# First mixer's scale and shift spread by TensorE instead of read back from memory; a new load order and a new placing of the adaLN slices

## The chip, the cores and the metric

One core of one Trainium2 chip. The metric is the device time of one execution in microseconds (us); lower is better. Times are given as the median of several runs, with the lowest and the highest.

## The reference, cut to what matters

The function is one inference step of a two-layer decoder trunk on 512 prompt tokens (one sequence, `D_MODEL` = 1024) and 8 sample tokens (eight sequences, one token each, with a paged cache of 2048 past positions). All data is float32. Layer 0 mixes tokens by multi-head latent attention (MLA), layer 1 by a causal pooling mixer; each is followed by PEER, a channel mixer that gathers 128 single-neuron experts per token.

```python
def rmsnorm(x, g):                     # x * rsqrt(mean(x*x) + EPS) * g
def modulate(h, shift, scale):
    return h * (1 + scale[:, None, :]) + shift[:, None, :]
def adaln(c, w, b):                    # c: one row per sequence, w: 1024 x 6144
    return jnp.split(jax.nn.silu(c) @ w + b, 6, axis=-1)

for l in range(DEPTH):
    sp = adaln(c_prompt, w_ada[l], b_ada[l])     # 1 row: shift, scale, gate, shift, scale, gate
    ss = adaln(c_sample, w_ada[l], b_ada[l])     # 8 rows
    hp = modulate(rmsnorm(xp, norm_mix[l]), sp[0], sp[1])
    hs = modulate(rmsnorm(xs, norm_mix[l]), ss[0], ss[1])
    ...   # MLA (l = 0) or pooling (l = 1) of hp, hs -> mp, ms
    xp = xp + sp[2][:, None, :] * mp
    xs = xs + ss[2][:, None, :] * ms
    ...   # the same with sp[3:6], ss[3:6] around PEER
```

MLA projects h by `w_mla_in` (1024 x 704) to a query latent (384), a key/value latent (256) and a rotary key (64), projects the query latent by `w_uq` (384 x 1536) and the key/value latent by `w_uk` and `w_uv` (256 x 1024 each), normalises and rotates per head, and attends. So nothing of the first mixer can start before shift and scale of layer 0, which are the first 2048 of the 6144 columns of `w_ada[0]`.

## The kernel before, in words

**Three stretches.** First the adaLN rows of both layers are computed while their 50 MB of weights stream in, with the projections of the first token tiles between them; then the attention of the prompt; then, for most of the time, the expert turns of PEER, in which GpSimd issues the gathers of expert rows, VectorE takes dot products and TensorE sums. The change touches the first stretch.

**The adaLN slices.** The 2 x 6144 columns are cut into 8 units of 1536 columns (`UNIT`), and each unit into 9 slices (`NSLICE`): eight of 128 weight rows by 1536 columns (768 KB) and one with the bias row. Slice n goes by a DMA of the SP queue into one of four slots of `ring` (`ADA_SLOTS`); the load of slice n waits on `ada_used`, until slice n-4 has been used. TensorE (line L617) multiplies a slice in four groups of 384 columns, which lie in four groups of 32 partitions of one bank (8 records of TensorE per slice), so at the end of a unit one bank holds 9 useful rows (8 samples, then the prompt) in each of the four groups. ScalarE (`ada_row`, L1145) copies that bank into `ada_stage[u % 2]` (128x384), and GpSimd's queue writes it to `ada_rows` in DRAM (L1447).

**What reads the rows.** For the first mixer SP waits until the rows of units 0 and 1 are stored (`ada_stored(2)`), then loads scale, shift and gate from `ada_rows`: for the prompt by a partition broadcast into `mod_mix` (3 x 512 KB), for the samples into `mod_smp`, and `norm_mix` by a broadcast into `hT`. VectorE (`set_mods`, L1494) forms (scale + 1) * norm gain. Then `norm` (L1498 to L1502) makes h of the sample tile and of prompt tile 0: sum of squares, inverse root by Newton steps, multiply, add; it signals `h_ready`.

**The order of the work.** TensorE, ScalarE and VectorE each run an order written out by hand. TensorE does slices 0 to 17 first, then `latents(0)`, `latents(1)`, `project(0)`, `project(1)`, `latents(2)`, `turn_heads(1)`, `project(2)`, `sample_absorb`, `latents(3)`, `attend(0)`. Index 0 is the sample tile, 1 to 4 are the prompt tiles. `latents` transposes h (L636) and multiplies by `w_in` in two halves (L660, 16 records each); `project` transposes the latents (L679 to L682), then multiplies by `w_uq` (L691, 18 records), `w_uk` (L695) and, for a prompt tile, `w_uv` (L702); `turn_heads` transposes the heads (L715 to L717); `sample_absorb` ends in 32 records of L735. Between these steps stand 19 numbered points (`ada_point`), and `ADA_PLAN` says how many of the slices 18 to 71 TensorE does at each: after the transposes of a `latents` and between its halves, three points in a `project` (ahead of L691, behind L691, at its end), one at the end of `turn_heads` and of `sample_absorb`. Before the first slice of a unit u >= 3 TensorE waits until ScalarE has copied unit u-1's bank. `attend(0)` waits for the rows of all units.

**The load queue (SP), in order:** constants, c, slices 0 to 3, x of the samples and of the four prompt tiles, slices to 13, `w_in` (2816 KB), slices to 17, `w_uq` (2304 KB), the wait for the stored rows, the seven loads of `mods` and `sample_mods`, `w_uk`, `w_uv`, `w_ukT` (1024 KB each), slices to 21, then after `h_ready` six gain vectors and the rotary tables, and the slices to 71. `project(0)` waits for all five projection weights before L691.

## Time and profile before

| | us |
|---|---|
| median of 3 runs | 3481.03 |
| lowest, highest | 3477.01, 3484.01 |
| the profiled execution | 3478.81 |
| its span | 3477.0 |
| busy in the span: TensorE, VectorE, GpSimd, ScalarE | 2769.2, 2276.8, 1211.8, 1038.8 |
| mean granted TensorE clock | 0.883 |

### The profile page before, as it was taken

Reading aid. Unit: us, or ns where it says so; the run is one execution under the profiler, and the core shown is the slowest. Engines: PE = TensorE matmul, PEld = TensorE weight load, DVE = VectorE, ACT = ScalarE, POOL = GpSimd, SP = SyncE. Lnnn points to the kernel's source line nnn. Section 1 sums busy time; section 2 is a strip of 40 time slices with the busy share of each in tenths; the row PEclk is TensorE's granted clock in tenths of the full one; section 3 lists DMA queues with packets and bytes.
Section 4 is the critical chain, followed back from the end, with each engine's and each line's share of the span. In section 5 each row is a group of like instructions: output and inputs, shape, how many; then the busy total and the mean of one; then the engine's idle time right before and its main releaser. Section 6 shows DMA issues by size and latency. Waiting matters only on the chain.

```text
span 3477.0 us, 39434 instructions
## 1 busy us (share of the span) xinstructions
PE 2769.2 (80%) x11227; PEld 1231.0 (35%) x11227; DVE 2276.8 (65%) x6373; ACT 1038.8 (30%) x4428; POOL 1211.8 (35%) x1077
## 2 busy tenths in 40 slices
PE   4988889979889957988989769979875775666765
PEld 0345554434444423434434234434331232112321
DVE  1454558887877856777777576777776645565455
ACT  0222224424334412433435314434421111111111
POOL 0000014433333423443434334434444344444443
PEclk9989999989999978999999979999988677777777
DMA  9650049999999998999999989999999999999998
GB/s 338 253 207 24 13 182 406 407 364 409 376 375 413 404 354 358 416 401 408 409 397 410 417 337 414 412 405 419 403 391 411 410 422 409 421 406 372 421 421 353
DMA packets 201876, 1266.40 MB, mean 364 GB/s; under 512 B 23762, under 2 KB 44803, under 8 KB 61874
## 3 DMA queue, kind: packets, MB, share of 16 engines
q0 software_dynamic: 150784, 1091.03, 76.9%
q1 hardware_dynamic: 50873, 172.85, 13.1%
q8 instruction: 89, 1.46, 0.2%
q14 instruction: 130, 1.06, 0.1%
HBM read 1260.46 MB, written 3.79 MB: 364 GB/s over the span
## 4 chain that ended last, share of the span: by engine, by line
PE 40%; DMA 29%; DVE 15%; issue 7%; ACT 3%; POOL 2%; SPq 1%; DVEq 0%; POOLq 0%; ACTq 0%; PEldq 0%
PE bank L1106 15%; DMA ring<-in_uv,work 10%; DMA big<-in_uv,work 8%; DMA mod_mix<-in_uv,work 7%; PE bank L844 6%; PE bank L956 5%; DVE ring L1946 2%; DMA ring<-in_w_ada 2%; PE bank L861 2%; PE bank L790 2%; ACT work L1425 1%; PE bank L660 1%; PE bank L617 1%; PE bank L691 1%; POOL ring L1464 1%
## 5 line engine op out<-in xcount | busy, mean ns | idle before, releaser
L1106 PE MATMUL bank<-ring,work 128*64 128x512 f32 (+1 forms) x2080 | 909.3, 710 | 276.6 <-ACT work L1425 276.2
L1464 POOL DMA_INDIRECT ring<-in_uv,work x520 | 608.8, 1171 | 944.5 <-PE bank L1106 818.8
L1946 DVE CUSTOM_DVE_ANT_0 ring<-ring,mod_smp 128x1024 f32<-128x1024 f32 x512 | 622.3, 1224 | 273.2 <-DMA ring<-in_uv,work 266.4
L1413 ACT ACTIVATE work<-work 128x2 f32<-128x2 f32 x520 | 105.2, 202 | 1509.9 <-DVE work L1946 1509.6
L1464 POOL DMA_INDIRECT big<-in_uv,work x260 | 299.6, 1152 | 682.8 <-PE bank L1106 367.9
L844 PE MATMUL bank<-big 128*128 128x512 f32 x1024 | 512.1, 623 | 0.0
L1106 PE MATMUL bank<-big,work 128*64 128x512 f32 (+1 forms) x1040 | 317.7, 730 | 152.8 <-ACT work L1425 152.6
L1106 PEld LDWEIGHTS bank<-ring,work 128*64 128x64 f32 (+1 forms) x2080 | 211.2, 153 | 627.7 <-ACT work L1425 387.5
L1946 DVE CUSTOM_DVE_ANT_0 big<-big,mod_smp 128x1024 f32<-128x1024 f32 x256 | 309.8, 1224 | 138.9 <-DMA big<-in_uv,work 135.0
L1106 PE MATMUL bank<-work 128*64 128x512 f32 (+1 forms) x520 | 293.8, 693 | 93.6 <-ACT work L1425 93.5
L1425 ACT ACTIVATE work<-small,work 128x64 f32<-128x64 f32 (+1 forms) x1040 | 303.2, 339 | 145.2 <-DVE work L1956 139.1
L1279 ACT ACTIVATE bank<-bank 128x128 f32<-128x128 f32 x1024 | 267.8, 261 | 160.6 <-PE bank L844 160.4
L1106 PE MATMUL bank<-mod_mix,work 128*64 128x512 f32 (+1 forms) x520 | 312.4, 732 | 0.0
L1464 POOL DMA_INDIRECT work<-in_uv,work x130 | 144.9, 1115 | 359.9 <-PE bank L1106 345.6
L844 PEld LDWEIGHTS bank<-big 128*128 128x128 f32 x1024 | 174.9, 190 | 214.2 <-issue 210.9
L956 PE MATMUL bank<-big 128*128 128x256 f32 x1024 | 235.9, 384 | 1.3 <-ACT big L1297 1.3
L1946 DVE CUSTOM_DVE_ANT_0 mod_mix<-mod_mix,mod_smp 128x1024 f32<-128x1024 f32 x128 | 156.5, 1223 | 86.4 <-DMA mod_mix<-in_uv,work 86.3
L1956 DVE TENSOR_TENSOR work<-work 128x2 f32<-128x2 f32 x520 | 80.8, 155 | 200.0 <-ACT work L1413 197.9
L956 PEld LDWEIGHTS bank<-big 128*128 128x128 f32 x1024 | 193.6, 192 | 48.9 <-issue 24.8
L1106 PEld LDWEIGHTS bank<-big,work 128*64 128x64 f32 (+1 forms) x1040 | 75.0, 157 | 342.2 <-ACT work L1425 173.8
L1279 ACT ACTIVATION_READ_ACCUMULATOR bank<-bank 128x1 f32 x1024 | 191.1, 187 | 0.0
L1946 DVE CUSTOM_DVE_ANT_0 work<-work,mod_smp 128x1024 f32<-128x1024 f32 x128 | 156.6, 1223 | 38.4 <-DMA work<-in_uv,work 35.5
(289 smaller groups left out, 3404.2 us busy)
## 6 DMA issues: line engine op xcount, KB each, us to landing
big<-in_wk SPq DMA_DIRECT2D x48, 1152.0 KB, 10.1
ring<-in_w_ada SPq DMA_DIRECT2D x64, 768.0 KB
work<-in_cache_mla SPq DMA_DIRECT2D x104, 160.0 KB, 8.9
ring<-in_uv,work POOLq DMA_INDIRECT x520, 11.8
big<-in_uv,work POOLq DMA_INDIRECT x260, 12.1
ring<-in_w_mla_out SPq DMA_DIRECT2D x1, 4096.0 KB, 13.0
big<-in_w_mla_out SPq DMA_DIRECT2D x4, 1024.0 KB, 11.6
mod_smp<-in_cache_mla SPq DMA_DIRECT2D x24, 160.0 KB, 12.7
```

The lines of the kernel that those rows point to most:

```text
L617: last = mm(ada_bank(u)[g * UROWS:(g + 1) * UROWS, 0:UGRP], cact[:, c, :] if c < DC else ones[0:1, 0:UROWS], ada_slot[n % ADA_SLOTS][k, g ...
L790: last = mm(pb[4 + b][:, :], oT[:, h * P:(h + 1) * P], w_out[:, h, b * 512:(b + 1) * 512], start=(h == 0), stop=(h == NH - 1))
L844: last = mm(pb[2 + half][:, :], cachedT[:, c * P:(c + 1) * P], w_uk[:, c, half * 512:(half + 1) * 512], start=(c == 0), stop=(c == KLC - 1))
L861: last = mm(pb[6][0:NH, 160:160 + KL], ps_s[:, g, :], cached[g][:, 0:KL] if g < NPG else cached_own, start=(g == 0), stop=(g == NPG))
L956: last = mm(pb[0][:, side * 2 * P:(side + 1) * 2 * P], wk[i % 2][:, c * 2 * NK + side * NK:c * 2 * NK + (side + 1) * NK], hT2[:, c, :], st ...
L1106: last = mm(out, diag[:, t % 2, j, 0:min(m, HALF)], s[:, D + half * 512:D + (half + 1) * 512], start=(k == 0 and (n < S0 or j == 0)), stop ...
L1279: last = act.activation(k, k, ACT.Square, accum_out=kss[:, at:at + 1])
L1413: act.activation(acts[:, t % 2 * GRP:(t % 2 + 1) * GRP], dots[:, t % 2 * GRP:(t % 2 + 1) * GRP], ACT.Gelu)\
L1425: act.activation(diag[:, t % 2, j, 0:o], scale_rows, ACT.Copy, scale=wts[:, at:at + 1]).then_inc(sem("diag_set"), 1)
L1464: pool.indirect_dma_start(slot[g % SLOTS], None, T["uv"].rearrange("l e d -> (l e) d"), bass.IndirectOffsetOnAxis(index[:, k * GRP + j:k * ...
L1946: dve.tensor_tensor_reduce(u, u, hb, 1.0, 0.0, ALU.mult, ALU.add, dots[:, at:at + 1]).then_inc(sem("dots_set"), 1)
L1956: tt(wts[:, cols], acts[:, cols], g_all[:, k * GRP:(k + 1) * GRP], ALU.mult).then_inc(sem("wts_set"), 1)
```

## The change

Shift, scale and gate of the first mixer no longer go through DRAM for the prompt; shift and scale no longer do for the samples. After each of units 0 and 1, TensorE multiplies the staged rows by one column of the identity matrix, spread over 128 columns: the product has the prompt's row in all 128 partitions. Each unit takes four such matmuls of 128x384 (`bc_ps`), and for groups 0 to 5 a second one with eight columns of the identity, which gives the eight sample rows in eight partitions (`smp_ps`). ScalarE copies the first kind into `mod_mix` (`keep_mods`), VectorE the second kind into `mod_smp` (`sample_mod`); three pairs of banks are used in turn. The rows are still written to DRAM, for later readers.

The first two tiles' `norm` is split: sums of squares and inverse roots (`norm_root`) come before the modulation is there, `norm_scale` after. The load queue has a new order: x of prompt tile 0 and the broadcast of `norm_mix` (now into `ks`) come after slice 11, x of the other tiles after slice 25, `w_in` after slice 17, and `w_uq` and `w_uk` after the gains and tables, `w_uv` after slice 29 and `w_ukT` after slice 33, each with a later wait of its own. `ADA_PLAN` distributes the same 54 slices otherwise.

```diff
--- before.py
+++ after.py
@@ -167,6 +167,18 @@
         ks_s = hbuf[:, 2, :]
         ada_stage = [pT[0][:, 0:UGRP], ring_all[:, ADA_SLOTS * UNIT + NH * QH:ADA_SLOTS * UNIT + NH * QH + UGRP]]
         ada_bank = lambda u: pb[u if u < 2 else 7]
+        spread_groups = [(u, g) for u in range(2) for g in range(4)]
+        SMP_GROUPS = 6
+
+        def mod_pieces(u, g):
+            at, end, out = u * UNIT + g * UGRP, u * UNIT + (g + 1) * UGRP, []
+            while at < end:
+                k_ = at // D
+                stop = min(end, (k_ + 1) * D)
+                out.append(((1, 0, 2)[k_], at - k_ * D, at - u * UNIT - g * UGRP, stop - at))
+                at = stop
+            return out
+
         rot_at = ZW + QH + NOPE + NH * QH
         rots = spare[:, rot_at:rot_at + NT * 2 * ROPE].rearrange("p (t a b) -> p t a b", t=NT, a=2)
         rot_of = lambda t: rots[:, t] if t < NT else rot[:, :, :]
@@ -282,7 +294,7 @@
         TURNS = len(at_turn)
         FIRST = -35
         AHEAD = -21
-        ADA_PLAN = (0, 2, 2, 2, 3, 3, 3, 3, 3, 3, 3, 3, 3, 3, 3, 3, 4, 4, 4)
+        ADA_PLAN = (1, 3, 0, 0, 4, 3, 2, 2, 4, 4, 2, 3, 5, 2, 4, 4, 4, 2, 5)
         ranked_rows = lambda n: P if n < S0 else SROWS
         outs_of = lambda n: P if n < S0 else NS
         layer_of = lambda n: (n // NT) if n < S0 else n - S0
@@ -370,7 +382,7 @@
...
@@ -418,26 +430,18 @@
                      (w_uv, T["w_uv"][0].rearrange("c h d -> c (h d)")))
 
             def load_mix_w(k):
-                ld(mix_w[k][0], mix_w[k][1].rearrange("(c p) n -> p c n", p=P), f"mix_w_in{k}")
+                ld(mix_w[k][0], mix_w[k][1].rearrange("(c p) n -> p c n", p=P), ("mix_w_in0", "mix_w_in1", "mix_w_in1", "w_uv_in")[k])
 
             ada_slices(0, ADA_SLOTS)
-            ld(x_tok[0:NS, NT, :], T["x_sample"].rearrange("b s d -> (b s) d"), "x_in")
-            for t in range(NT):
-                ld(x_tok[:, t, :], T["x_prompt"][0, t * P:(t + 1) * P, :], "x_in")
-            ada_slices(ADA_SLOTS, NSLICE + 5)
+            ld(x_tok[0:NS, NT, :], T["x_sample"].rearrange("b s d -> (b s) d"), "x_in0")
+            ada_slices(ADA_SLOTS, NSLICE + 3)
+            ld(x_tok[:, 0, :], T["x_prompt"][0, 0:P, :], "x_in0")
+            sp.wait_ge(sem("c_act"), 1)
+            ld(ks, T["norm_mix"][0].partition_broadcast(P), "x_in0")
+            ada_slices(NSLICE + 3, 2 * NSLICE)
             load_mix_w(0)
-            ada_slices(NSLICE + 5, 2 * NSLICE)
-            load_mix_w(1)
-            ada_stored(2)
-            mods(mod_mix, 0, 0, "prompt", P, T["norm_mix"][0])
-            sample_mods(0, 0)
-            load_mix_w(2)
-            load_mix_w(3)
-            ld(w_ukT, T["w_ukT"], "mix_w_in4")
             ada_slices(2 * NSLICE, 2 * NSLICE + ADA_SLOTS)
             w.next("smp_mods_set")
-            w.next("mods_set")
-
             w.next("h_ready")
             o = 0
             for a, size in (("g_q_lat", QL), ("g_kv_lat", KL), ("g_kn_rope", ROPE), ("g_qn_nope", NOPE), ("g_qn_rope", ROPE), ("g_kn_nope", NOPE)):
@@ -445,7 +449,18 @@
                 o += size
             ld(rot[:, :, :], T["rot"].rearrange("p (t a b) -> p t a b", t=NT + 1, a=2)[:, NT], "rot_in")
             ld(rots, T["rot"].rearrange("p (t a b) -> p t a b", t=NT + 1, a=2)[:, 0:NT], "rot_in")
-            ada_slices(2 * NSLICE + ADA_SLOTS, UNITS * NSLICE)
+            w.next("mods_set")
+            load_mix_w(1)
+            load_mix_w(2)
+            more = 2 * NSLICE + ADA_SLOTS
+            ada_slices(more, more + ADA_SLOTS)
+            for t in range(1, NT):
+                ld(x_tok[:, t, :], T["x_prompt"][0, t * P:(t + 1) * P, :], "x_in")
+            ada_slices(more + ADA_SLOTS, more + 2 * ADA_SLOTS)
+            load_mix_w(3)
+            ada_slices(more + 2 * ADA_SLOTS, more + 3 * ADA_SLOTS)
+            ld(w_ukT, T["w_ukT"], "w_ukT_in")
+            ada_slices(more + 3 * ADA_SLOTS, UNITS * NSLICE)
             for i, t in enumerate(mla_order):
                 w.next("row_ready")
                 n = tokens(t)
@@ -610,6 +625,8 @@
                     ada_at[0] += 1
                     u, c = divmod(n, NSLICE)
                     pe.wait_ge(sem(f"ada_w_in{n % ADA_SLOTS}"), 16 * (n // ADA_SLOTS + 1))
+                    if c == 0 and u == 2:
+                        pe.wait_ge(sem("smp_dve"), SMP_GROUPS)
                     if c == 0 and u >= 3:
                         pe.wait_ge(sem("ada_row"), u)
                     k = slice(0, P) if c < DC else slice(0, 1)
@@ -625,7 +642,26 @@
                     ada_slices(ADA_PLAN[ada_point_no[0]])
                 ada_point_no[0] += 1
 
-            ada_slices(2 * NSLICE)
+            def spread_mods(u):
+                pe.wait_ge(sem("ada_row"), u + 1)
+                for j, (u_, g) in enumerate(spread_groups):
+                    if u_ != u:
+                        continue
+                    if j >= 3:
+                        pe.wait_ge(sem("bc_act"), j - 2)
+                    mm(pb[2 + j % 3 * 2][:, 0:UGRP], ident[:, g * UROWS + NS:g * UROWS + NS + 1].to_broadcast([P, P]),
+                       ada_stage[u], start=True, stop=True).then_inc(sem("bc_ps"), 1)
+                    if j < SMP_GROUPS:
+                        if j >= 3:
+                            pe.wait_ge(sem("smp_dve"), j - 2)
+                        mm(pb[3 + j % 3 * 2][0:NS, 0:UGRP], ident[:, g * UROWS:g * UROWS + NS],
+                           ada_stage[u], start=True, stop=True).then_inc(sem("smp_ps"), 1)
+
+            ada_slices(NSLICE + 3)
+            spread_mods(0)
+            ada_slices(NSLICE - 3)
+            spread_mods(1)
+            pe.wait_ge(sem("bc_act"), len(spread_groups))
 
             def transpose_h(t, hb):
 
@@ -684,8 +720,7 @@
                 ada_point()
                 w.next("zT_ready")
                 if i == 0:
-                    for k in range(1, 5):
-                        w.next(f"mix_w_in{k}", 16)
+                    w.next("mix_w_in1", 16, 2)
                 for b in range(3):
                     for c in range(QLC):
                         mm(pb[(2, 3, 6)[b]][0:n, :], cqT[:, c, 0:n], w_uq[:, c, b * 512:(b + 1) * 512], start=(c == 0), stop=(c == QLC - 1))
@@ -697,6 +732,8 @@
                 if t < NT:
                     if t >= 2:
                         pe.wait_ge(sem("x_mixed"), t - 1)
+                    if i == 1:
+                        w.next("w_uv_in", 16)
                     for b, bank in enumerate(value_bank(t)):
                         for c in range(KLC):
                             last = mm(bank[:, :], latT[:, c, :], w_uv[:, c, b * 512:(b + 1) * 512], start=(c == 0), stop=(c == KLC - 1))
@@ -730,6 +767,7 @@
                     last = pe.transpose(pb[5][0:ROPE, h * NS:(h + 1) * NS], q3[:, h, NOPE:QH], ident[0:n, 0:n])
                 last.then_inc(sem("qkT_ps"), 1)
                 pe.wait_ge(sem("qkT_ready"), 2)
+                w.next("w_ukT_in", 16)
                 for c in range(KLC):
                     for h in range(NH):
                         last = mm(pb[2][:, (c * NH + h) * NS:(c * NH + h + 1) * NS], w_ukT[:, h, c * P:(c + 1) * P],
@@ -1151,8 +1189,18 @@
                         ada_row()
                 ada_point_no[0] += 1
 
-            ada_row()
-            ada_row()
+            def keep_mods(u):
+                for j, (u_, g) in enumerate(spread_groups):
+                    if u_ != u:
+                        continue
+                    act.wait_ge(sem("bc_ps"), j + 1)
+                    for m, to, at, size in mod_pieces(u, g):
+                        last = act.activation(mod_mix[:, m, to:to + size], pb[2 + j % 3 * 2][:, at:at + size], ACT.Copy)
+                    last.then_inc(sem("bc_act"), 1)
+
+            for u in range(2):
+                ada_row()
+                keep_mods(u)
 
             def copy_hT(t):
                 w.next("hT_ps")
@@ -1493,18 +1541,23 @@
                 w.next(*loads)
                 d(stt(m[0:n, 0, :], m[0:n, 0, :], 1.0, gain_[0:n, :], ALU.add, ALU.mult), "mods_set" if loads[0] == "mods_in" else "smp_mods_set")
 
-            def norm(xt, hb, m, n):
+            def norm_root(xt, hb, n, col):
 
                 d(stt(hb[0:n, :], xt[0:n, :], 1.0, xt[0:n, :], ALU.mult, ALU.mult, accum_out=tiny[0:n, 0:1]))
                 d(ts(tiny[0:n, 1:2], tiny[0:n, 0:1], 1.0 / D, EPS, ALU.mult, ALU.add))
-                inverse_root(tiny[0:n, 2:3], tiny[0:n, 1:2], newton[0:n, 0:1], d)
-                d(stt(hb[0:n, :], xt[0:n, :], tiny[0:n, 2:3], m[0:n, 0, :], ALU.mult, ALU.mult))
+                inverse_root(tiny[0:n, col:col + 1], tiny[0:n, 1:2], newton[0:n, 0:1], d)
+
+            def norm_scale(xt, hb, m, n, col):
+
+                d(stt(hb[0:n, :], xt[0:n, :], tiny[0:n, col:col + 1], m[0:n, 0, :], ALU.mult, ALU.mult))
                 d(tt(hb[0:n, :], hb[0:n, :], m[0:n, 1, :], ALU.add), "h_ready")
 
-            w.next("x_in", 16, NT + 1)
+            def norm(xt, hb, m, n):
+
+                norm_root(xt, hb, n, 2)
+                norm_scale(xt, hb, m, n, 2)
+
             w.next("consts_in", 16)
-            set_mods(mod_mix, P)
-            set_mods(mod_smp, NS, loads=("smp_mods_in", 16, 3))
             gq, gkv, gkr = gain_all[:, 0:QL], gain_all[:, QL:QL + KL], gain_all[:, QL + KL:ZW]
             gqn, gqr, gkn = (gain_all[:, ZW:ZW + NOPE], gain_all[:, ZW + NOPE:ZW + QH], gain_all[:, ZW + QH:ZW + QH + NOPE])
 
@@ -1516,9 +1569,8 @@
             def latents_norm(i):
 
                 t = mla_order[i]
-                if i >= 2:
-                    dve.wait_ge(sem("zT_ps"), i)
-                    dve.sem_inc(sem("link_done"), 1)
+                dve.wait_ge(sem("zT_ps"), i)
+                dve.sem_inc(sem("link_done"), 1)
                 norm(x_tok[:, t, :], h_of(t), mod_mix if t < NT else mod_smp, tokens(t))
 
             def rows_norm(i):
@@ -1723,16 +1775,38 @@
             def add_mixed(t):
                 dve.wait_ge(sem("mix_ps"), t + 1)
                 dve.sem_inc(sem("link_done"), 1)
+                if t == 0:
+                    dve.wait_ge(sem("bc_act"), len(spread_groups))
+                    dve.sem_inc(sem("link_done"), 1)
                 add_rows(t, mod_mix[:, 2, :], "x_mixed", pb[4:6])
 
-            latents_norm(0)
-            latents_norm(1)
+            def sample_mod(j):
+                u, g = spread_groups[j]
+                dve.wait_ge(sem("smp_ps"), j + 1)
+                for m, to, at, size in mod_pieces(u, g):
+                    if m < 2:
+                        last = dve.tensor_copy(mod_smp[0:NS, m, to:to + size], pb[3 + j % 3 * 2][0:NS, at:at + size])
+                last.then_inc(sem("smp_dve"), 1)
+
+            w.next("x_in0", 16, 3)
+            norm_root(x_tok[:, NT, :], h_of(NT), NS, 2)
+            norm_root(x_tok[:, 0, :], h_of(0), P, 3)
+            for j in range(SMP_GROUPS):
+                sample_mod(j)
+            dve.wait_ge(sem("smp_dve"), SMP_GROUPS)
+            d(stt(mod_smp[0:NS, 0, :], mod_smp[0:NS, 0, :], 1.0, ks[0:NS, :], ALU.add, ALU.mult), "smp_mods_set")
+            norm_scale(x_tok[:, NT, :], h_of(NT), mod_smp, NS, 2)
+            dve.wait_ge(sem("bc_act"), SMP_GROUPS)
+            dve.sem_inc(sem("link_done"), 1)
+            d(stt(mod_mix[:, 0, :], mod_mix[:, 0, :], 1.0, ks, ALU.add, ALU.mult), "mods_set")
+            norm_scale(x_tok[:, 0, :], h_of(0), mod_mix, P, 3)
             w.next("gains_in", 16, 6)
             d(stt(gqn, gqn, SCALE, gkn, ALU.mult, ALU.mult))
             d(ts(gqr, gqr, SCALE, None, ALU.mult))
             w.next("rot_in", 16, 2)
             rows_norm(0)
             rows_norm(1)
+            w.next("x_in", 16, NT - 1)
             latents_norm(2)
             for part in range(6):
                 heads_norm(1, part)
```

## Rows read from the trace of the kernel before

**Rows 1.** Engines by stretch: busy us (x instructions) each, granted clock, DMA share, GB/s.
```profile
0.00:54.70 54.70, 26.99 (x144) 3.65 (x144) 1.31 (x4) 2.04 (x4) 2.64 (x9) 1.00 0.96 363
54.70:77.00 22.30, 0.00 (x0) 0.02 (x1) 7.85 (x18) 0.48 (x1) 2.04 (x4) 1.00 0.82 293
77.00:149.40 72.40, 67.72 (x344) 25.63 (x344) 24.24 (x86) 12.88 (x26) 4.10 (x8) 1.00 0.70 255
149.40:229.60 80.20, 71.65 (x436) 35.42 (x433) 43.99 (x99) 17.08 (x32) 8.19 (x16) 0.94 0.70 253
229.60:500.00 270.40, 226.17 (x863) 140.70 (x862) 143.71 (x409) 68.70 (x160) 7.58 (x8) 0.89 0.15 55
```

**Rows 2.** Waits of TensorE, 54.7 to 229.6 us: total us, times, longest.
```profile
PE bank L636 <- DVE hbuf L1502: 22.4, 1, 22.4
PE bank L617 <- DMA ring<-in_w_ada: 5.6, 6, 1.2
```

**Rows 3.** Timeline of the way through DRAM: start, us, engine, line, operation.
```profile
54.69 0.49 ACT L1145 ACTIVATE ring<-bank 128x384 f32<-128x384 f32 x1 [24.76 <-PE bank L617]
68.60 1.22 DVE L1494 SCALAR_TENSOR_TENSOR mod_mix<-mod_mix,hT 128x1024 f32<-128x1024 f32 x1 [62.00 <-DMA hT<-in_norm_mix]
71.10 1.21 DVE L1498 SCALAR_TENSOR_TENSOR hbuf<-x_tok 8x1024 f32<-8x1024 f32 x1
74.34 1.27 DVE L1501 SCALAR_TENSOR_TENSOR hbuf<-x_tok,tiny,mod_smp 8x1024 f32<-8x1024 f32 x1
75.65 1.21 DVE L1502 TENSOR_TENSOR hbuf<-hbuf,mod_smp 8x1024 f32<-8x1024 f32 x1
76.90 1.23 DVE L1498 SCALAR_TENSOR_TENSOR hbuf<-x_tok 128x1024 f32<-128x1024 f32 x1
80.29 1.28 DVE L1501 SCALAR_TENSOR_TENSOR hbuf<-x_tok,tiny,mod_mix 128x1024 f32<-128x1024 f32 x1
```

**Rows 4.** Timeline of TensorE, slices 3, 4, 5 and 11.
```profile
13.77 1.51 PE L617 MATMUL bank<-ring,work 128*32 128x384 f32 x8 [0.60 <-DMA ring<-in_w_ada]
20.77 1.51 PE L617 MATMUL bank<-ring,work 128*32 128x384 f32 x8 [5.49 <-DMA ring<-in_w_ada]
22.66 1.51 PE L617 MATMUL bank<-ring,work 128*32 128x384 f32 x8 [0.38 <-DMA ring<-in_w_ada]
35.06 1.51 PE L617 MATMUL bank<-ring,work 128*32 128x384 f32 x8 [1.18 <-DMA ring<-in_w_ada]
```

**Rows 5.** Timeline of TensorE's weight loads in latents(0), 128x352 each.
```profile
80.04 0.14 PEld L660 LDWEIGHTS bank<-big,hT 128*8 128x8 f32 x1 [0.45 <-issue]
80.62 0.14 PEld L660 LDWEIGHTS bank<-big,hT 128*8 128x8 f32 x1 [0.45 <-issue]
82.36 0.09 PEld L660 LDWEIGHTS bank<-big,hT 128*8 128x8 f32 x1 [0.21 <-issue]
82.66 0.09 PEld L660 LDWEIGHTS bank<-big,hT 128*8 128x8 f32 x1 [0.20 <-issue]
```

**Rows 6.** The chain of waits: one slot refilled while the queue is idle.
```profile
148.27 4.23 DMA ring<-in_w_ada
```

**Rows 7.** Timeline of TensorE: slice points, project(2), a row wait, latents(3), attend(0).
```profile
170.83 2.14 PE L617 MATMUL bank<-ring,work 128*32 128x384 f32 x24
177.81 7.99 PE L691 MATMUL bank<-big,work 128*128 128x512 f32 x18
207.90 1.51 PE L617 MATMUL bank<-ring,work 128*32 128x384 f32 x8 [0.70 <-ACT work L1145]
224.78 5.00 PE L660 MATMUL bank<-big,hT 128*128 128x352 f32 x16
229.61 0.38 PE L751 MATMUL bank<-work 128*128 128x128 f32 x2
```

**Rows 8.** Engines by stretch around the drop of the granted clock, columns as Rows 1.
```profile
203.00:206.00 3.00, 3.00 (x21) 0.77 (x24) 0.00 (x0) 2.45 (x4) 0.00 (x0) 0.50 0.29 35
250.00:260.00 10.00, 6.23 (x20) 4.06 (x19) 9.03 (x32) 2.56 (x8) 0.00 (x0) 0.54 0.00 1
```

More of the change, by code:

```diff
@@ L371, in mark @@
                 return self.given[name]
-        for name in ("first_in", "first_set", "value_ps", "value_out", "value_ready", "own_used", "o_ready0", "o_ready1", "x_in", "consts_in", "c_in", "ada_used", "ada_row", "ada_out0", "ada_out1", "table_in", "mix_w_in0", "mix_w_in1", "mix_w_in2", "mix_w_in3", "mix_w_in4", "out_w_in", "gains_in", "rot_in",
+        for name in ("first_in", "first_set", "x_in0", "bc_ps", "bc_act", "smp_ps", "smp_dve", "value_ps", "value_out", "value_ready", "o_ready0", "o_ready1", "x_in", "consts_in", "c_in", "ada_used", "ada_row", "ada_out0", "ada_out1", "table_in", "mix_w_in0", "mix_w_in1", "w_uv_in", "w_ukT_in", "out_w_in", "gains_in", "rot_in",
                      "mods_in", "pool_in", "state_in", "rows_out", "own_out", "own_in",
```

## The prediction

> **What bounds the kernel now.** I read the table of engines by stretch first. The trace falls into three parts: up to 229.6 us, where `attend(0)` starts; to 500 us, where the DMA share is only 0.15 and the attention runs on TensorE, VectorE and ScalarE; and the expert turns. The change touches only the first [rows 1]. The reader should see that this part has two limits. Up to 54.7 us the DMA share is 0.96 and TensorE waits for slices: loading bounds it. From 54.7 to 77.0 us TensorE does nothing at all, and the list of waits gives it one wait of 22.4 us, for VectorE's h [rows 1, 2]. From 77.0 to 229.6 us the DMA share is 0.70 while TensorE is busy for 67.72 + 71.65 = 139.4 of 152.6 us: TensorE bounds it, with 13.2 us idle, of which 5.6 are waits for slices [rows 1, 2].
>
> The 22 us hold this: the last copy of a unit's bank ends at 55.2, then come the stores, the wait, the seven loads, until VectorE starts at 68.60: 13.4 us through DRAM. Then VectorE works in series: two `set_mods` to 71.10, the sample's root to 74.34 (3.24), scale and shift 2.5, h ready at 76.9 [rows 3].
>
> **The change part by part.**
>
> *Start of the stream.* Slice 3 was used at 13.77, slice 4 only at 20.77, because 2.1 MB of x lay ahead of it; the usual step is 22.66 - 20.77 = 1.89 us. Without x the gap of 7.00 shrinks to 1.89, so slices 4 to 11 come 5.1 us earlier: slice 11 starts at 30.0 instead of 35.06 and ends at 31.5 [rows 4]. The x tile and the norm gain (2 x 512 KB) follow it; at 1.89 us per 768 KB they take 2.5 us and are in at 32.5. x of tiles 1 to 3 and `w_in` still travel, later, beside TensorE's work.
>
> *Spread of unit 0.* Eight matmuls of 128x384. No row has this shape; the nearest are the 128x352 records of L660, whose starts are 0.58 us apart at first and 0.30 us later [rows 5]. That is the lower (1.2 GHz) and the upper (2.4 GHz) level of TensorE's clock, with the granted clock at 1.00 in both. Two records per matmul and 384/352 make 1.27 us or 0.64 us each. The eight then take 10.2 or 5.1 us. After waits for slices TensorE runs at the lower level (slices take 1.51 there, and 2.14/3 = 0.71 in a run of three at the upper one [rows 4, 7]), so I take the lower level and check it against the release: VectorE has x at 32.5, makes both roots in 3.24 + 3.39 = 6.6 us [rows 3], and frees the first sample bank near 39.7, about when the seven matmuls ahead of the next one end (40.4 at the lower level). So this step ends between 40.5 and 41.8 either way: 41.5. ScalarE's copies of 128x384 take 0.49 us each [rows 3] and stay ahead of the matmuls.
>
> *Slices 12 to 17.* Slices 12 to 15 are in their slots by then. 16 can only be asked for when 12 has been used; a refill with an otherwise idle queue took 4.23 us [rows 6]. At the lower level: 12 used at 43.0, 16 in at 47.3, used at 48.8, bias slice 50.3. At the upper level: 42.2, 46.4, 47.2, 47.9. The row copy adds 0.6: the second spread starts at 50.9 or 48.5.
>
> *Spread of unit 1 and h.* Four matmuls bring the last sample group: 5.1 or 2.6 us; then VectorE has one short copy (0.3, an estimate from the 0.49 of ScalarE's 128x384), (scale+1)*gain 1.22, scale 1.27, shift 1.21 [rows 3]. h of the samples is ready at 60.0 or 55.1. I take 57.5, the middle, since the engine works closer together towards the end of this step. Before it was 76.9: **19.4 us gained**, between 16.9 and 21.8. h of tile 0 comes 3.8 us behind it, long before `latents(1)`. `w_in` follows slice 16 by 2816 KB, 7 us, and is in at about 54.
>
> The Trainium skill ("DMA: Bandwidth & Descriptors", on the fixed part of a transfer) puts about 2 us on every DMA beside its bytes. By that the store and the load that go away cost some 4 us of fixed time, and their 2.1 MB about 5 more; the trace has 13.4 us for the whole way, and this is what I subtract from.
>
> *From h to `attend(0)`.* The matmuls are the same ones: 139.4 us busy. This holds a drop of the granted clock (0.94 over 80.2 us, so 80.2 x 0.06 = 4.8 us; 0.50 at 203 to 206 us [rows 1, 8]), which I keep. Idle time I placed by walking through the new order with these durations: slice 0.71, half of `latents` 5.0, `w_uq` 8.0, copies between. What becomes late:
> - nothing fills points 2 and 3 any more (0 and 0 slices for 2 and 2), so `latents(1)` waits 1.0 for z, 1.3 for ScalarE's copy of hT, and `project(0)` 1.1 for z: 3.4 us. Price if the slices had stayed: none.
> - `project(1)` waits for the copies of `project(0)` behind two slices instead of four: 1.7.
> - with 4, 3 and 2 slices at a point, units now end in the middle of points: slices 27, 36, 45, 54 each wait for ScalarE's row copy, which cost 0.70 where it was seen [rows 7], 63 waits behind ScalarE's value copies, 1.9: together 4.7.
> - a load can only be asked for when the slot is free. Points 10, 12, 13 and 17 follow another point closely or want five slices with four slots: 2.1, 2.2, 1.0 and 1.0 us by the 4.23 of a refill and 1.89 per further slice [rows 4, 6]. Some are hidden in VectorE's row (project(2) needs it anyway).
> - `turn_heads` and small waits of copies: about 2.4.
>
> That is 18.5 us idle in place of 13.2, **5 us lost**, with bounds of 0 (waits that merge) and 12 (each of the eleven points from 7 to 17 also waits once for the 1.1 to 1.2 us seen at most for a slice before). The weights are in time: `w_uq` and `w_uk` about 75 us, L691 wants them at 90; `w_uv` 100, wanted at 123; `w_ukT` 111, wanted at 181. What is queued behind a waiting slice on TensorE is the next step of the chain, so each of these waits is paid in full. SP's new waits (`smp_mods_set`, `h_ready`, `mods_set`) hold back only gains and `w_uq`, until about 61 us.
>
> So `attend(0)` starts at 57.5 + 139.4 + 18.5 = 215.4; with the merging of waits that I saw in the walk (its own sum gave 212.5) I take **213.6**: 16 us earlier than 229.6. Behind it the order and all dependences are the old ones: `w_out` is asked for at that point too, and the DMA queue is nearly empty (0.15) [rows 1], so the 16 us carry to the end. 3478.8 - 16 = 3462.8 us for the profiled execution. The median of the runs shown is 2.2 above that execution, inside their spread of 7; I stay with 3463.
>
> **A rule against this.** In the trace the granted clock fell to 0.50 just after 120 us in which TensorE was over 90% busy, and again at 250 to 260 us, where TensorE was 62% busy [rows 1, 8]. The Trainium skill ("TensorE: Matmul & The Clock Gate", Part 1) says that the default is the slow clock and that activity releases it. Read so, the denser new stretch would keep the full clock; the measured drop in the busiest stretch says otherwise, and the measurement decides.
>
> **The rivals.**
> - *No drop, upper level.* If the clock drop doesn't fall into the shorter stretch (4.8 less) and the spreads run at the upper level (2.4 less), the gain is 23 to 24: 3455. For: the stretch from h on is 16 us shorter. Against: the drop came in full work, and the work is the same.
> - *The ring becomes the limit.* The stretch moves the same 38 MB of slices and some 8 MB of other loads in fewer us. If all eleven points from 7 on wait for a refill, by 0.8 us each more than I have, 9 us more go: gain 7, 3472. For: DMA share 0.70 with only three or four slices per point, so it rises to about 0.8. Against: largest wait for a slice before is 1.2.
> - *Slower: the clock drop lengthens.* TensorE works from 31 us on with little rest, where it rested from 54.7 to 77.0. Place: 60 to 213 us. At 0.50 each us of drop costs half a us of work; the drop of about 10 us would have to grow by 32 us to eat the gain of 16, by 46 to be slower by 7. With 60 more: 3463 + 30 = 3493. For: 0.50 and 0.54 occur [rows 8]. Against: mean 1.00 from 77.0 to 149.4 at 94% busy [rows 1].
> - *No carry.* The stretch shortens, but attention or gathers give it back: 3479. Against: nothing behind 229.6 waits for an event of the first stretch other than its end.
>
> **How the numbers follow.** Forecast 0.60 (its own range 3457 to 3469), no drop 0.14, ring 0.12, clock 0.07, no carry 0.07. A measurement tells 0.2%, 7 us, from no change. Faster: 0.60 + 0.14 + 0.12 less 0.02 for rings beyond 3474 = 0.84; same: 0.07 + 0.01 = 0.08; slower 0.08. The range for 8 in 10 takes in the fast case and most of the ring case: 3452 to 3475.
>
> **What would show it.** The profile after should have h ready (first L636 of `latents(0)`) between 55 and 60 us instead of 77.0; slice 4 near 15.7; no idle of TensorE over 7 us after 20 us; TensorE busy 135 to 140 us between h and `attend(0)`, idle 14 to 20, with waits for ScalarE's row copy; `attend(0)` at 210 to 217; the distance from there to the end unchanged within 3 us. An h later than 62 us, idle over 25 us, or a clock under 0.9 over the stretch would make it wrong.

## The result, and the profile after

Twenty runs of the changed kernel have a median of 3472.62 us (3465.63 to 3482.80), twenty of the kernel before 3480.07 (3472.63 to 3487.37). The ratio is 0.9978, 95% interval 0.9969 to 0.9986: 7.5 us, or 0.22%, faster. The forecast was 3463, 16 us under the profiled execution of before. The direction was right, and the size was less than half of it.

The profiled execution of after has a span of 3473.7 us. First the engines by stretch (busy us and count of TensorE, weight loads, VectorE, ScalarE, GpSimd; then granted clock, DMA share, GB/s), then the stretch from h to `attend(0)` in one row:

```profile
0.00:31.06 31.06, 15.69 (x96) 2.31 (x97) 1.31 (x4) 2.04 (x3) 2.64 (x9) 0.82 0.90 317
31.06:56.50 25.44, 18.42 (x80) 5.25 (x77) 12.38 (x36) 4.54 (x11) 2.05 (x4) 0.88 0.84 314
56.50:140.30 83.80, 73.33 (x366) 29.19 (x367) 31.07 (x92) 14.06 (x28) 4.09 (x8) 0.94 0.84 324
140.30:220.70 80.40, 70.00 (x413) 35.11 (x412) 35.54 (x81) 15.87 (x30) 8.19 (x16) 0.92 0.64 230
56.50:220.70 164.20, 143.33 (x777) 64.29 (x778) 66.60 (x172) 29.93 (x58) 12.28 (x24) 0.93 0.74 278
```

Against [rows 1] the idle 22 us are gone, and the stretch behind them has grown from 152.6 to 164.2 us. It has 20.9 us idle in place of 13.2 and 143.3 busy in place of 139.4, for the same matmuls. TensorE's timeline (start, us, line, operation, idle time before it and its releaser) shows the way to h, and where `attend(0)` begins:

```profile
16.33 1.14 PE L634 MATMUL bank<-ring,work 128*32 128x384 f32 x8 [1.80 <-DMA ring<-in_w_ada]
31.06 1.65 PE L652 MATMUL bank<-work,small 128*128 128x384 f32 x2
50.59 0.91 PE L652 MATMUL bank<-ring,small 128*128 128x384 f32 x2
56.51 0.63 PE L672 MATMUL bank<-small,hbuf 8*128 8x8 f32 x8 [2.78 <-DVE hbuf L1553]
220.68 0.39 PE L789 MATMUL bank<-work 128*128 128x128 f32 x2
```

Slice 4 starts at 16.33 instead of 20.77 [rows 4], h comes at 56.5 instead of 77.0 [rows 1]. Of these 20.5 us only 8.9 are left at `attend(0)`. The list of TensorE's waits in the stretch (total us, times, longest), to be read against [rows 2]:

```profile
PE bank L634 <- DMA ring<-in_w_ada: 9.9, 8, 2.7
PE bank L634 <- ACT work L1183: 2.2, 3, 0.8
PE bank L715 <- issue: 1.9, 1, 1.9
PE bank L634 <- ACT ring L1183: 1.5, 2, 0.8
PE bank L696 <- ACT hT L1170: 1.4, 1, 1.4
```

Waits for slices went from 5.6 to 9.9 us and waits for the row copy from 0.7 to 3.7. The wait of `latents(1)` for ScalarE's copy of hT, 1.4, is new, and the one in front of `project(1)` grew from 0.6 to 1.9; in `project(2)` one of 1.9 us for VectorE is gone. The timeline shows what happens behind `turn_heads`, at the point with five slices:

```profile
155.63 2.79 PE L634 MATMUL bank<-ring,work 128*32 128x384 f32 x32
161.11 0.85 PE L634 MATMUL bank<-ring,work 128*32 128x384 f32 x8 [2.68 <-DMA ring<-in_w_ada]
165.20 0.85 PE L634 MATMUL bank<-ring,work 128*32 128x384 f32 x8 [1.26 <-DMA ring<-in_w_ada]
```

Four slices are there; the fifth is asked for only when the first has been used, and TensorE stands for 2.68 us.

The 3.9 us more of busy time have a place too. Two groups of records, with the waits in front of them:

```profile
75.33 11.15 PE L696 MATMUL bank<-big,hT 128*128 128x352 f32 x32 [1.37 <-ACT hT L1170]
189.76 6.03 PE L773 MATMUL bank<-keep,big 128*128 128x8 f32 x32 [0.62 <-ACT keep L1170]
```

The kernel before did the first 32 records in 5.00 + 5.00 us and the second 32 in 4.56; and 16 records of `latents(2)`, 5.00 there, took 5.90 at 137.8 us. Together that is 3.5 of the 3.9 us.

Two rows of ten us each show the granted clock: 0.83 with TensorE three quarters busy, which no row of this stretch of before had, and 0.54 with TensorE busy 9.3 of 10 us, which answers to [rows 8].

```profile
130.00:140.00 10.00, 7.47 (x57) 3.12 (x46) 9.34 (x20) 1.77 (x3) 0.00 (x0) 0.83 0.91 335
190.00:200.00 10.00, 9.30 (x53) 6.34 (x56) 0.00 (x0) 2.94 (x5) 0.21 (x1) 0.54 0.50 181
```

### The profile page after: what moved, and what is told of

Same layout as the page of the kernel before. It is cut to its first block, busy times and chain, and to the rows that moved or that the text cites. A ratio compares the mean times of both kernels' runs of the same rounds, so it can differ in the third digit from the quotient of the medians.

```text
span 3473.7 us, 39504 instructions
## 1 busy us (share of the span) xinstructions
PE 2771.9 (80%) x11255; PEld 1237.1 (36%) x11255; DVE 2278.1 (66%) x6380; ACT 1041.5 (30%) x4438; POOL 1221.4 (35%) x1077
## 4 chain that ended last, share of the span: by engine, by line
PE 41%; DMA 29%; DVE 15%; issue 8%; ACT 3%; POOL 3%; SPq 2%; DVEq 0%; POOLq 0%; ACTq 0%; PEldq 0%
PE bank L1144 14%; DMA ring<-in_uv,work 11%; DMA big<-in_uv,work 7%; PE bank L882 7%; DMA mod_mix<-in_uv,work 7%; PE bank L994 5%; DVE ring L2020 2%; PE bank L899 2%; DMA ring<-in_w_ada 2%; PE bank L828 2%; PE bank L696 1%; ACT work L1473 1%; POOL ring L1512 1%; PE bank L634 1%; PE bank L726 1%
## 5 line engine op out<-in xcount | busy, mean ns | idle before, releaser
L1144 PE MATMUL bank<-ring,work 128*64 128x512 f32 (+1 forms) x2080 | 898.0, 706 | 278.6 <-ACT work L1473 278.4
L1512 POOL DMA_INDIRECT big<-in_uv,work x260 | 311.2, 1197 | 686.2 <-PE bank L1144 365.0
L1144 PE MATMUL bank<-mod_mix,work 128*64 128x512 f32 (+1 forms) x520 | 300.5, 708 | 0.0
```

The lines of the kernel that those rows point to most:

```text
L1144: last = mm(out, diag[:, t % 2, j, 0:min(m, HALF)], s[:, D + half * 512:D + (half + 1) * 512], start=(k == 0 and (n < S0 or j == 0)), stop ...
L1512: pool.indirect_dma_start(slot[g % SLOTS], None, T["uv"].rearrange("l e d -> (l e) d"), bass.IndirectOffsetOnAxis(index[:, k * GRP + j:k * ...
```

## The experiments

"Stretch" is h to `attend(0)`. All numbers but the last column are of one trace each, the ratio is that of the timed runs to the kernel before on the same chip, with its 95% interval.

| kernel | h | attend(0) | stretch | busy | idle | clock | waits for slices | ratio |
|---|---|---|---|---|---|---|---|---|
| before | 77.0 | 229.6 | 152.6 | 139.4 | 13.2 | 0.97 | 5.6 | |
| before, again | 75.8 | 227.8 | 152.0 | 138.7 | 13.3 | 0.95 | 5.7 | |
| after | 56.5 | 220.7 | 164.2 | 143.3 | 20.9 | 0.93 | 9.9 | 0.9978 (0.9969-0.9986) |
| after, again | 57.0 | 216.9 | 159.9 | 141.4 | 18.5 | 0.94 | 7.5 | |
| e1 after, old plan | 59.4 | 223.7 | 164.3 | 144.9 | 19.4 | 0.92 | 12.1 | 0.9977 (0.9961-0.9992) |
| e2 before, new plan | 76.6 | 242.7 | 166.1 | 147.2 | 18.9 | 0.90 | 7.9 | 1.0030 (1.0016-1.0044) |
| e3 after, x first | 62.4 | 223.4 | 161.0 | 141.9 | 19.1 | 0.94 | 8.1 | 0.9991 (0.9975-1.0006) |
| e4 after, half by partitions | 56.4 | 228.8 | 172.4 | 148.0 | 24.4 | 0.88 | 15.4 | 0.9981 (0.9965-0.9997) |
| e5 after, half by columns | 55.7 | 210.9 | 155.2 | 141.6 | 13.6 | 0.93 | 2.7 | 0.9935 (0.9920-0.9950) |
| e6 after, fine points | 58.5 | 210.2 | 151.7 | 139.5 | 12.2 | 0.97 | 3.5 | 0.9934 (0.9918-0.9949) |
| e7 after, fillers | 58.6 | 220.6 | 162.0 | 147.7 | 14.3 | 0.93 | 8.1 | 0.9959 (0.9943-0.9975) |
| e8 after, weights early | 58.0 | 225.1 | 167.1 | 143.3 | 23.8 | 0.92 | 16.2 | 0.9962 (0.9947-0.9976) |
| e11 before, fine points | 76.2 | 225.6 | 149.4 | 141.6 | 7.8 | 0.97 | 0 | 0.9983 (0.9969-0.9996) |

**e1: the old plan in the changed kernel.**

```diff
-        ADA_PLAN = (1, 3, 0, 0, 4, 3, 2, 2, 4, 4, 2, 3, 5, 2, 4, 4, 4, 2, 5)
+        ADA_PLAN = (0, 2, 2, 2, 3, 3, 3, 3, 3, 3, 3, 3, 3, 3, 3, 3, 4, 4, 4)
```

> The changed kernel with the old ADA_PLAN (0,2,2,2,3,3,...), everything else of the change kept. Theory 'placing': the stretch from h to attend(0) grew from 152.6 to 164.2 us because points 2 and 3 are empty and later points ask for 4 or 5 slices of a ring of four; with the old plan the stretch goes back to 154 to 158 us, attend(0) starts at 211 to 215, time 8 to 12 us below the kernel before plus what the changed one has. Rival 'bytes': the stretch must carry the same bytes in less time, so any plan waits about as long; attend(0) at 219 to 222 as in the changed kernel. Rival 'clock': the granted clock (0.93 instead of 0.97 over the stretch) takes the time; attend(0) at 218 to 221 as well, with fewer waits for slices but a lower clock.

The stretch did not shrink, and `attend(0)` at 223.7 lies outside all three cases. The empty points and row waits went (row copy 0.7), but waits for slices rose to 12.1 us, one of 3.4. So under the new load queue the two plans come out alike in time (0.9977 and 0.9978): the old one pays in waits for slices what the new one pays elsewhere.

**e2: the new plan in the kernel before** (the same edit the other way round).

> The kernel before with the new ADA_PLAN alone. Theory 'placing': the new plan costs here too, attend(0) at 236 to 241 instead of 229.6, time 6 to 10 us above the kernel before, with waits for slices of 9 to 12 us instead of 5.6. Rivals 'bytes' and 'clock': the stretch starts as late as ever and DMA has room (share 0.70), so attend(0) stays within 2 us of 229.6 and the time is the same.

`attend(0)` came 13 us later and the time rose by 0.3% (10 us). "Bytes" and "clock" as the expectation put them fall: without the tight start the plan alone costs 5.7 us idle, and 7.8 us more busy time came with it. Its own waits are as long as in after: row copy 2.2 + 1.5, hT 1.4.

**e3: x of all prompt tiles at the start.** The loads of tiles 0 to 3 move ahead of slice 4.

> The changed kernel with x of all prompt tiles loaded at the start again (after x of the samples), new plan kept. By the prediction's first step slice 4 then starts at 21 instead of 16.3 and h of the samples is ready 4 to 5 us later, at 61 us. Theory 'placing' (the stretch is set by TensorE and the ring): attend(0) is as much later, 224 to 226. Rival 'bytes': the 1.5 MB that no longer travel in the stretch give 3 to 4 us back, attend(0) at 221 to 222.

h came at 62.4, 5.9 us later, so this term of the prediction holds (5.1). `attend(0)` came 2.7 us later than in the one trace of after and 6.5 later than in the other; the expectation's two cases lie inside that scatter, and this one trace does not separate them. By the timed runs (0.9991, interval up to 1.0006) the change with x first cannot be told from the kernel before.

**e4 and e5: the slices with half their bytes.** e4 loads 64 of 128 partitions, e5 half the columns of all partitions; TensorE multiplies as before. The other half of a slot keeps old data, so the later modulations, and what hangs on them, come out wrong. The edit of e5:

```diff
-                    if c < DC:
+                    if c < DC and n >= 2 * NSLICE:
+                        ld(ada_slot[n % ADA_SLOTS][:, 0:UNIT // 2], T["w_ada"][l, c * P:(c + 1) * P, k * UNIT:k * UNIT + UNIT // 2], f"ada_w_in{n % ADA_SLOTS}")
+                    elif c < DC:
```

> The changed kernel, but of the weight slices 18 to 71 only the upper 64 of 128 partitions are loaded (the rest of a slot keeps old data, so the later modulations are wrong); TensorE's work is the same. Theories 'placing' and 'bytes': the waits for slices go (9.9 us) and attend(0) starts at 209 to 212; since placing also costs waits for row copies (3.7) and empty points, not less than 205. Rival 'clock': attend(0) at 218 or later, with a granted clock below 0.93. What the attention and the expert turns make of an earlier attend(0) is read here too: if all is carried, the end comes as much earlier as attend(0).

> The changed kernel, but of the weight slices 18 to 71 only the first 768 of 1536 columns are loaded, on all 128 partitions (the other half of a slot keeps old data, so the later modulations are wrong); TensorE's work is the same. The half by partitions moved at 158 GB/s with a DMA share of 0.66, so it did not halve the transfer time; this one should. Theory 'loads' (closing the gap of 22 us took away the time in which 6.5 MB were loaded beside an idle TensorE, and the stretch now waits for slices and drops the clock behind these waits): the 9.9 us of waits for slices go to under 2, the granted clock returns to 0.96 or more, attend(0) at 208 to 212. Rival 'placing alone' (empty points, row copies): attend(0) at 211 to 215. Rival 'clock alone': 217 or later, clock 0.93 or below.

e4 was a badly made experiment, and missed by all its cases: half the partitions do not take half the time (between 110 and 160 us a load took 6.3 us from issue to landing, median, against 5.2 in after and 3.5 in e5), and the waits rose. e5 did what was wanted: waits for slices 2.7 us, `attend(0)` at 210.9, inside "loads". The clock did not return (0.93), so that part of "loads" fell, and 3.7 us of row waits and 1.4 + 1.9 of the others stayed, as "placing" has it. So 5 to 7 of the 18.5 and 20.9 us idle in the two traces of after are the wait for bytes or for slots, and some 7 are waits that come from where the slices stand; of these 7 the kernel before had 1.3 (0.7 and 0.6).

**e6: finer points in the changed kernel.** Slices may also stand inside `w_uq`, `w_uk` and `w_uv`, and the number of slices at each point is new. The load queue changed with it: x of tiles 1 to 3 ahead of slice 23 instead of 26, `w_uv` ahead of 26 instead of 30, `w_ukT` ahead of 49 instead of 34. A cut of the edit, in `project` (L726 on):

```diff
                         mm(pb[(2, 3, 6)[b]][0:n, :], cqT[:, c, 0:n], w_uq[:, c, b * 512:(b + 1) * 512], start=(c == 0), stop=(c == QLC - 1))
-                ada_point()
+                    ada_point()
                 for b in range(2):
+                    if b:
+                        ada_point()
...
```

> The changed kernel with more and finer points: slices may also stand between the three banks of w_uq, between the two of w_uk and of w_uv; 30 points with 2,0,2,0,3,2,1,3,0,3,2,1,3,2,1,0,0,4,2,4,1,2,1,1,3,2,2,2,2,3 slices, w_uv asked for ahead of slice 26, w_ukT ahead of 49, x of tiles 1 to 3 ahead of 23. Same bytes. Theory 'placing': TensorE's idle time in the stretch falls from 20.9 to 7 to 11 us and the clock loses less behind waits: attend(0) at 206 to 213, time 8 to 14 us under the changed kernel. Rival 'bytes': the loads set the length whatever the order, attend(0) at 218 to 221, time as the changed kernel.

`attend(0)` at 210.2, idle 12.2 us, clock 0.97, ratio 0.9934: with 297 GB/s over the stretch, more than after moved. "Bytes" falls. How much of the gain is the finer points and how much the new order of the loads no run here separates. This version beats both kernels: 3460.14 us, median of 6 runs, where the kernel before had 3485.70 beside it. Its row of the stretch and its first wait:

```profile
58.50:210.20 151.70, 139.45 (x776) 59.02 (x777) 66.63 (x172) 29.95 (x58) 12.28 (x24) 0.97 0.79 297
PE bank L633 <- DMA ring<-in_w_ada: 3.5, 6, 1.0
```

**e7: matmuls without use in the waits.**

> The changed kernel with seven matmuls of 128x384 whose result nobody reads, put where TensorE waits anyway: one ahead of the wait for z in latents(1), two ahead of the wait for hT, two at the head of project(0) and two at the head of project(1), 0.64 us each at the upper level. Theory 'the clock falls behind waits': the granted clock of 70 to 80 us goes from 0.83 to 1.00, and latents(1) to project(0) takes 1 to 2 us less. Rival 'it falls by load or by chance': the clock of these 10 us stays at 0.8 to 0.9 or varies elsewhere, and attend(0) is not earlier than 220 us.

The rows of 70 to 80 us, of after and then of e7:

```profile
70.00:80.00 10.00, 7.54 (x25) 4.21 (x24) 5.66 (x28) 2.10 (x4) 0.00 (x0) 0.83 1.02 419
```

```profile
70.00:80.00 10.00, 9.67 (x36) 4.38 (x35) 3.85 (x21) 2.10 (x4) 0.00 (x0) 1.00 1.02 417
```

With TensorE busy through waits of 1.1 and 1.4 us, the granted clock stayed at 1.00 there. But the second trace of after has the same two waits unfilled (1.09 and 1.38), and its clock stayed at 1.00 as well:

```profile
70.00:80.00 10.00, 7.54 (x31) 3.75 (x29) 5.33 (x26) 2.10 (x4) 0.00 (x0) 1.00 1.02 418
```

Six traces have these two waits unfilled: after twice, e2, e3, e4 and e5. In five of them the 32 records of `latents(1)` behind the waits took 11.1 to 11.3 us at a lower clock, in the sixth 9.73, as in e7. So "the clock falls behind waits" is supported at this place, not proven: one filled trace against one unfilled exception. Over the whole stretch e7 has a mean clock of 0.93, as after has; the clock fell at 160 to 170 (0.83), 190 to 200 (0.56) and 200 to 210 us (0.76), h came 2.1 us later, and `attend(0)` was not earlier, as the rival has it. What a filled wait is worth stays under the scatter.

**e8: spread with the old plan and all weights early.**

> The spread with the old plan, and all five projection weights and x of tiles 1 to 3 ahead of slice 18 (8.2 + 1.5 MB), as the kernel before had them ahead of h. h stays at 56 to 60 us. Theory 'bytes': same bytes, DMA share near 1 until 110 us either way, so attend(0) at 219 to 224 as in the changed kernel. Theory 'placing': slice 18 arrives at 68 to 71 us, 6 us after TensorE wants it, and this wait is not made good: attend(0) at 225 to 229, the time that of the kernel before within 5 us.

"Placing": `attend(0)` at 225.1, with one wait for slice 18 that is not made good:

```profile
74.75 0.87 PE L632 MATMUL bank<-ring,work 128*32 128x384 f32 x4 [9.24 <-DMA ring<-in_w_ada]
```

Slice 18 arrived at 74.8, later than the 68 to 71 expected. The time does not follow: 0.9962, by four runs, is not slower than after, and so the expected time near that of the kernel before was missed. The execution in the trace was the slowest of the four (3480.46, the others 3471.28 to 3472.98), so I rest on it here only for what TensorE waited for.

The gap of 22 us had been useful: while VectorE prepared h, 22.3 us at 293 GB/s brought in 6.5 MB [rows 1]. My reading is that without the gap somebody waits for them, unless they are asked for in the order in which they are needed; the 9.24 us of e8 are such a wait.

**Both kernels once more, and finer points in the kernel before.**

> The kernel before once more, for a second trace. h at 77 and attend(0) within 2 us of 229.6, if the first trace was a usual one; the stretch from attend(0) to the end was 3247.4 us there, and 3247 to 3254 in the nine others. If the gain of the change is partly given back behind attend(0), this one again lies at 3247 to 3249; if the difference was scatter, anywhere from 3247 to 3254. If the clock's drops differ from run to run, attend(0) may move by 3 us.

> The changed kernel once more. h at 56 to 59 us (one kernel with the same start had 59.4), the stretch to attend(0) 161 to 166 us with 19 to 22 us idle; the idle time is set by the order and should repeat within 1 us, the busy time follows the clock and may move by 3.

> The kernel before with finer points and 0,2,2,4,1,3,1,0,0,4,1,1,3,1,1,0,1,2,4,3,2,2,1,1,3,2,2,1,2,4 slices; no spread, its own load order. If finer placing is worth as much here as in the changed kernel (13 us), attend(0) is at 217 to 220 and the spread adds only the rest. If it only pays where the loads are tight, the kernel before, with 13.2 us idle and 5.6 of them for slices, gains 2 to 6: attend(0) at 224 to 228, time 2 to 6 us below the kernel before, and the spread with fine points stays 15 us or more ahead of it.

The second traces say how far one trace can be trusted: `attend(0)` moves by 2 us before and 4 us after, idle by 0.1 and 2.4 (1 was expected; the stretch of after, 159.9, and its idle 18.5 lie just under what was expected for them), and the time from `attend(0)` to the end was 3247.4 and 3252.8 before, 3253.0 and 3252.7 after. e11 took all waits for slices away and gained 3.1 us at `attend(0)` (228.7 to 225.6) and 0.17% in time, its lower case. With fine points on both sides the spread, with its load queue as e6 has it, is worth 15.4 us at `attend(0)` (225.6 to 210.2), and 0.9983 against 0.9934 is 17 us in the timed runs.

## Why the prediction was right and wrong

- **Start of the stream: held.** Slice 4 at 16.3 for 15.7 (4.4 us gained for 5.1), first spread at 31.1 for 31.5.
- **Spread and h: held, and slightly better.** A matmul of the spread took 0.74 to 0.85 us between starts in the second spread, where I had 0.64 for the upper level, and 1.3 to 1.6 at first, where I had 1.27. h at 56.5 and 57.0 for 57.5. Two kernels with the same code up to h had 58.6 and 59.4, at a lower granted clock (0.67 and 0.74 at 50 to 60 us for 0.89), so 2 to 3 us of this term are chance.
- **Weights in time: held.** No wait for one of them stands in the list.
- **Idle time of the stretch: the sum held, what I made of it did not.** I had 18.5 us; the traces have 20.9 and 18.5. The places were those predicted: empty points, five row copies (3.7 for 4.7), the fifth slice (2.68 for 2.2). But "price if the slices had stayed: none" was misread: of the three waits at the empty points, those of 1.1 and 1.2 us stand in the trace of before as well, and only hT's 1.4 is new. And I then took 2 us off again on the ground of my walk's own total. Waits for slices were also larger than I had (7.5 to 9.9 for 6.3).
- **Busy time: the failed step.** I kept 139.4 us, "the same matmuls", with the one drop of the granted clock. They took 143.3 and 141.4. The drop near 200 us was there again (0.54 at 190 to 200), with 6.03 us for records that took 4.56; new were drops at 50 to 80 and at 130 to 140 us, with TensorE busy 7.5 of 10 us in the rows of 70 to 80 and of 130 to 140. Clock lost over the stretch, (1 - clock) x length: 4.6 and 7.6 us before, 11.5 and 9.6 after. The 4.6 is too low: `latents(0)` of that trace began at the lower level at a granted 1.00 [rows 5], 6.28 us for 15 records that take 4.61 in e1.
- **What moved the clock: in part open.** What ran ahead of a drop speaks for waits. In the thirteen traces every drop that begins between h and `attend(0)` begins right behind waits of TensorE, but for one in each trace: that one begins while the 32 records of 128x8 of `sample_absorb` run, in all thirteen. So the "drop in full work" of the prediction was misread too: the engine was busy by time, with matmuls of eight columns. The rival with a clock drop named denser work as the cause; the traces point to waits between the work. How far the waits explain the drops stays open: e6, with few waits, is back at 0.97 and 139.5 busy, but e5 and e7 with 13.6 and 14.3 us idle, about as before, still had 0.93, and e11 at 0.97 had 141.6 busy (its `latents(0)` too began at the lower level: 7.23 us for the 15 records). The Trainium skill ("TensorE: Matmul & The Clock Gate", Part 1) has activity open the clock gate and idle time close it. The drops behind waits (0.83 at 130 to 140 us, behind waits of 1.42 and 1.12) agree with it better than I granted.
- **Together:** the forecast had 213.6 for `attend(0)`, the traces 220.7 and 216.9. The mean, 218.8, is 9.9 us before the mean of the two before, for the 16 forecast. The 5.2 us by which it is late are 3.0 of busy time, 1.8 of merging that did not happen and 1.2 of idle time, less 0.8 for an earlier h; another 0.9 is that the first trace of before was later than the mean of the two.
- **The carry: neither shown nor refuted.** 9.9 us at `attend(0)` and 7.5 in the medians; whether the 2.4 us between are given back behind it stays open, since the rest of the two traces of before differs by 5.4. The sign that the prediction named, a rest unchanged within 3 us, failed against the first trace of before (3253.0 for 3247.4) and held against the second (3252.8).
- **The ring as the limit** had 3472 and came out nearest in time, in part by luck: it wanted 9 us more of waits for slices than the forecast, and they were 1.2 and 3.6 more. It is only half of what happened: e5 puts 5 to 7 us of idle on the loads, e2 shows that the plan costs about as much in the kernel before.

## What to carry to other kernels

An idle gap of the bounding engine may be paying for something: before it is closed, add up what the other engines and the queues did in it, and where they will do it instead. When background work is put between steps by hand, its grain matters as much as its amount: here the same slices in smaller portions, never more than the ring holds, and with the loads in another order, were worth twice as much again on top of the change. And a sum of busy times carried over from a trace needs the engine's clock to stay as it was: here the same matmuls took 2 to 4 us more at a granted clock of 0.93 to 0.94 in place of 0.95 to 0.97.

## What the runs showed of the hardware that I had not expected

- Behind short waits the clock often falls. Behind 1.1 and 1.4 us idle the next 32 records took 11.1 to 11.3 us in five traces of six and 9.73 in the sixth, and 9.73 with the waits filled.
- A drop can begin while TensorE is busy. In all thirteen traces one begins within the 32 records of 128x8 in `sample_absorb`; they took 3.74 us where it came near their end (e6 and the second trace of before) and 6.03 where it came 1.1 us after their start (after).
- A load of half the partitions is no half load, as the rows of the stretch of e4 and of e5 show:

```profile
56.40:228.80 172.40, 147.96 (x777) 65.92 (x778) 66.59 (x172) 29.92 (x58) 12.28 (x24) 0.88 0.66 158
```

```profile
55.70:210.90 155.20, 141.55 (x777) 62.69 (x778) 66.58 (x172) 29.92 (x58) 12.29 (x24) 0.93 0.52 172
```

64 of 128 partitions moved 158 GB/s at a DMA share of 0.66, half the columns of all partitions 172 GB/s at 0.52; the longest wait for a slice was 5.2 us in the first and 1.6 in the second.
